# Ten buffers instead of eight for the expert loads of the first MoE block

### Which function is being tuned?

```python
N_EXPERTS, TOP_K, D_FF = 32, 4, 1024
# w_gate_up (1, 32, 1024, 2048), w_down (1, 32, 1024, 1024), float32

def run_block(args):
    tok, g, e = args
    xb = xf[tok]
    hgu = xb @ w_gu[e] + b_gu[e]
    glu, lin = jnp.split(hgu, 2, axis=-1)
    glu = jnp.minimum(glu, SWIGLU_LIMIT)
    lin = jnp.clip(lin, -SWIGLU_LIMIT, SWIGLU_LIMIT)
    act = glu * jax.nn.sigmoid(SWIGLU_ALPHA * glu) * (lin + 1.0)
    y = act @ w_down[e] + b_down[e]
    return y.astype(jnp.float32) * g[:, None]
```

### Which lines change?

In block 0, `expert_unit` gives unit `m` the buffer `m % 10`: 0 to 7 are the ring's, 8 is `extra`, 9 is `spare`. Before, units from 10 on went round the ring of eight alone. The wait for a place becomes `m - 9` uses for all units of block 0 from 10 on (before, that held up to 17, and `m - 7` from 18 on), so it differs for units 18 to 27. After block 0 each buffer of the ring has been filled three times (0, 10, 20 and so on); unit 4 of block 1 goes into the buffer that units 0, 10 and 20 had, with the wait that it had before, `24 * b + m - 7`. In the loop and in the last block the ring has eight buffers as before, with the order turned by two places. The wait of `gfin` is for unit 18 in `extra`.

```diff
         def expert_unit(b, m):
 
-            if isinstance(b, int) and m == 8:
-                return extra, extra_in, 16
-            if isinstance(b, int) and m == 9:
-                return spare[:, :], spare_in, 16
-            k = m if isinstance(b, int) and m < 8 else m - 2
-            slot = MOE_SLOT[k % 8]
-            return ring[:, slot, :], expert_in[slot], 48 * b + 16 * (k // 8 + 1)
+            if isinstance(b, int):
+                if m % 10 >= 8:
+                    return ((extra, extra_in), (spare[:, :], spare_in))[m % 10 - 8] + (16 * (m // 10 + 1),)
+                slot = MOE_SLOT[m % 10]
+                return ring[:, slot, :], expert_in[slot], 16 * (m // 10 + 1)
+            slot = MOE_SLOT[(m - 4) % 8]
+            return ring[:, slot, :], expert_in[slot], 48 * b + 16 * ((m - 4) // 8 + 1)
...
-                    sp.wait_ge(expert_used, 24 * b + (m - 9 if isinstance(b, int) and m <= 17 else m - 7))
+                    sp.wait_ge(expert_used, m - 9 if isinstance(b, int) else 24 * b + m - 7)
...
-            sp.wait_ge(expert_used, 9)
+            sp.wait_ge(expert_used, 19)
```

### Where does the old version spend its time?

The page is one execution under the profiler, slowest core; times in us unless marked ns, Lnnn a source line. Parts: engine busy times, 40 slices in busy tenths (PEclk is TensorE's granted clock), DMA queues, the critical chain, the costliest instruction groups (busy, mean ns, idle before and its releaser), DMA issues.

```text
span 1254.7 us, 15204 instructions
## 1 busy us (share of the span) xinstructions
PE 1212.2 (97%) x6150; PEld 591.8 (47%) x6150; DVE 426.5 (34%) x777; ACT 290.4 (23%) x475; POOL 20.4 (2%) x27
## 2 busy tenths in 40 slices
PE   8999999999999999999999999999999999999996
PEld 8989998988533333333333333333333333333332
DVE  6656557655322222222222223222222222222223
ACT  6796464554310000100100001000100000000002
POOL 1011002000000000000000000000000000000000
PEclk9999999999999999999999999999999999999999
DMA  9453445865798999999999999999999999999995
GB/s 337 169 186 125 150 177 201 299 262 202 294 431 354 427 427 427 427 428 429 427 428 430 429 427 427 431 428 427 429 430 427 428 430 429 427 427 431 427 426 217
DMA packets 56312, 455.98 MB, mean 363 GB/s; under 512 B 5072, under 2 KB 9552, under 8 KB 31696
## 3 DMA queue, kind: packets, MB, share of 16 engines
q1 hardware_dynamic: 56272, 455.41, 88.1%
HBM read 453.30 MB, written 1.05 MB: 362 GB/s over the span
## 4 chain that ended last, share of the span: by engine, by line
PE 72%; DMA 24%; DVE 2%; ACT 1%; issue 0%; SPq 0%; DVEq 0%; ACTq 0%
PE bank L906 25%; DMA ring<-in_w_gate_up 22%; PE bank L932 13%; PE bank L502 6%; PE bank L504 6%; PE bank L503 6%; PE bank L850 3%; PE bank L867 3%; PE bank L860 1%; DMA ring<-in_w_down 1%; PE bank L879 1%; PE bank L896 1%; PE bank L922 1%; DVE ring_split L1314 1%; PE bank L763 0%
## 5 line engine op out<-in xcount | busy, mean ns | idle before, releaser
L906 PE MATMUL bank<-ring,scr 128*64 128x512 f32 x2048 | 457.1, 596 | 22.1 <-DMA ring<-in_w_gate_up 20.6
L906 PEld LDWEIGHTS bank<-ring,scr 128*64 128x64 f32 x2048 | 139.8, 137 | 320.2 <-issue 261.8
L932 PE MATMUL bank<-ring,scr 128*64 128x512 f32 x992 | 226.5, 598 | 2.1 <-DMA ring<-in_w_down 2.0
L1685 DVE TENSOR_TENSOR xs<-bank,xs 128x512 f32<-128x512 f32 x128 | 82.3, 685 | 358.5 <-PE bank L867 358.4
L1217 ACT ACTIVATE scr<-scr 128x512 f32<-128x512 f32 x32 | 20.2, 630 | 561.4 <-DVE scr L1708 561.4
L932 PEld LDWEIGHTS bank<-ring,scr 128*64 128x64 f32 x992 | 65.9, 136 | 121.1 <-issue 114.6
L1314 DVE TENSOR_TENSOR ring_split<-ring,ring_split 128x1024 fp32r<-128x1024 f32 x88 | 106.2, 1221 | 47.4 <-ACT ring_split L986 46.5
L986 ACT ACTIVATE ring_split<-ring 128x1024 fp32r<-128x1024 f32 x88 | 92.2, 1060 | 67.9 <-PE bank L504 61.6
L1708 DVE TENSOR_SCALAR scr<-bank 128x512 f32<-128x512 f32 x32 | 22.1, 691 | 222.6 <-PE bank L906 222.6
L502 PE MATMUL bank<-hT_split,ring_split 128*128 128x256 f32 x320 | 91.1, 285 | 0.3
L503 PE MATMUL bank<-xn_split,ring_split 128*128 128x256 f32 x320 | 90.2, 282 | 0.0
(11 more groups left out here) (244 smaller groups left out, 1014.0 us busy)
## 6 DMA issues: line engine op xcount, KB each, us to landing
ring<-in_w_gate_up SPq DMA_DIRECT2D x128, 2048.0 KB, 30.0
ring<-in_w_down SPq DMA_DIRECT2D x62, 2048.0 KB, 32.5
ring<-in_w_in SPq DMA_DIRECT2D x9, 2048.0 KB, 8.3
ring<-in_w_mem_kv SPq DMA_DIRECT2D x4, 2048.0 KB, 8.3
ring<-in_w_out SPq DMA_DIRECT2D x2, 2048.0 KB, 8.8
ring<-in_w_mem_q SPq DMA_DIRECT2D x2, 2048.0 KB, 8.1
ring<-in_w_mem_o SPq DMA_DIRECT2D x2, 2048.0 KB, 7.9
ring<-in_w_in SPq DMA_DIRECT2D x4, 512.0 KB, 7.3
```

The lines of the kernel that those rows point to most:

```text
L906: ins = pe.matmul(bank[k // 2][SLOTS * (k % 2):SLOTS * (k % 2) + SLOTS, :], xe[:, (j + 1) % 2, 2 * (q % 2) + r, q // 2, :], w[:, r, HALF * ...
L932: ins = pe.matmul(bank[2][SLOTS * h:SLOTS * h + SLOTS, :], actT[:, P * r + SLOTS * q:P * r + SLOTS * q + SLOTS], w[:, r, HALF * h:HALF * h ...
L1685: ins = dve.tensor_tensor(part, bank[b + h][:, :], part, ALU.add)
```

### How long did it take before?

| what | value |
|---|---|
| time, median of 3 | 1257.45 us (1256.85 to 1257.73) |
| profiled execution, own time | 1256.44 us |
| its span | 1254.7 us |
| TensorE (PE) busy | 1212.2 us, 97% |
| VectorE (DVE) busy | 426.5 us, 34% |
| ScalarE (ACT) busy | 290.4 us, 23% |
| HBM read | 453.30 MB, 362 GB/s over the span |
| L906 idle before, released by gate_up loads | 20.6 us, 20 times |
| L932 idle before, released by down loads | 2.0 us, 2 times |
| gate_up loads | 128 of 2048 KB, median 30.0 us from issue to landing |
| down loads into the ring | 62 of 2048 KB, median 32.5 us |
| down loads into extra and spare | 1 each, 14.2 and 12.4 us |

### What happened to the run time?

The kernel needs nearly the same time, 0.21% less.

The changed kernel takes 1255.2 us (median; 1253.57 to 1257.37) against 1257.7 us of the kernel before, both measured again side by side. The ratio is 0.9979, 95% interval 0.9973 to 0.9984: faster by 2.6 us, with 2.0 to 3.4 us inside the interval. The profiled execution has a span of 1251.8 us.

A forecast was written before the change was run, and what follows sets the result against it. The stream of expert loads on the full DMA engines was taken to set the end: 5.6 us won, less 1.8 and 0.6 lost, gives 3.2, so 1257.45 - 3.2, about 1254.3 us, range 1252.8 to 1256.7.

The forecast's parts named there:

- one term too small: At the return to eight buffers: unit 30, issued at 436.71 us, flows from 438.5, after 28 and 29 finish; 0.6 us lost.
- the end follows the stream of expert loads: Whole kernel: a step of six loads costs 29.4 us, TensorE needs 27.9, so the load stream's end sets the end.
- this hole close whole: At 372 to 384 us: unit 18 waits for use 9, not 11, so the idle stretch goes; 5.6 us won.
- the first piece: At the return to eight buffers: unit 28, issued at 426.34 us, lets flow resume only near 428.1; 1.8 us lost.
- The step that failed: Behind 426 us: flow resumes near 428.1, with units 28 and 29 done by 437.9 and only unit 30's 0.6 us lost.
- Slower by six units in a row: At the return to eight: units 28 to 33 each pay 1.8 us, 10.8 against 5.6 won; about 1262.7 us; slower 0.04.
- no change: Holes after 426 us twice as large as estimated would leave the time within 0.2%; chance 0.28.
- 1.7 us or more to spare: Units after unit 30: each has its place in the ring in time, by at least this margin, so no further loss.

### Why was the prediction right, with one term too small?

**What sets the end.** The prediction said that the end follows the stream of expert loads, not TensorE. The profile after bears it out: between 600 and 1200 us the stream runs at 428 GB/s in both kernels (windows of before, then of after), from 806 us on (833 us in the changed kernel) TensorE waits for a load in every step, and the 2.7 us by which the stream was ahead from 450 us on arrived as 2.6 us of time (interval 2.0 to 3.4).

```profile
600.00:1200.00 600.00, 580.38 (x2597) 195.14 (x2595) 144.79 (x293) 55.15 (x102) 0.00 (x0) 1.00 1.01 428
```

```profile
600.00:1200.00 600.00, 582.44 (x2611) 196.31 (x2609) 145.37 (x293) 55.17 (x102) 0.00 (x0) 1.00 1.01 428
```

By the Trainium skill, page "DMA: Bandwidth & Descriptors", section "Where 436 GB/s comes from", the 16 SBUF ports give 435.2 GB/s together. The trace agrees: the stream runs just under it, at 427 to 430 GB/s over 800 us. The same section puts the HBM side of one core near 358 GB/s as the limit of such loads; here, in a kernel that runs on one core, the loads come at 428 GB/s, and the measurement decides.

**What the change wins.** Ahead of the change the stream stood idle for 5.6 us between 372 and 384 us (227 instead of 428 GB/s), since unit 18 was to go where unit 10 had been and waited for its use. The prediction had this hole close whole; it did, with 427 GB/s in that stretch and a stream 5.5 us ahead. This is the main cause of the measured gain: with the ten buffers and the new order kept, but the old waits put back for units 18 to 27, the hole was back (5.6 us) and the kernel took 1258.16 us, ratio 1.0001 (0.9992 to 1.001). With only units 18 and 19 early it won 1.5 us, behind a new hole of 3.9 us.

**What the return to eight costs.** The prediction had 2.4 us given back right behind the written-out block, in two pieces: 1.8 us of restart, as unit 28 is issued when the queue has just run empty, and a gap of 0.6 us before unit 30, which is issued late. That the return costs stream time, and where, was right, and the first piece was 1.7 us. The second was too small: from 430 to 444 us the stream lost 0.3 + 0.9 = 1.1 us, not 0.6. So the sum was 5.5 - 2.8 = 2.7 us where 3.2 was predicted.

The step that failed takes the stream as flowing at 428 GB/s from the moment at which unit 28 flows, but for that one gap. It did not: units 29 and 30 landed 5.4 and 5.5 us after the unit ahead of each (the middle of the 16 parts in which a load's landing is told), where the stream takes 4.9, although unit 29 was issued at 430.73, 3.1 us before unit 28 landed. Windows of the changed kernel:

```profile
424.00:426.00 2.00, 2.00 (x12) 0.54 (x8) 0.00 (x0) 0.00 (x0) 0.00 (x0) 1.00 1.02 434
434.00:436.00 2.00, 2.00 (x12) 0.72 (x10) 0.87 (x4) 0.00 (x0) 0.00 (x0) 1.00 1.03 385
436.00:438.00 2.00, 2.00 (x12) 0.71 (x10) 0.00 (x0) 0.00 (x0) 0.00 (x0) 1.00 0.91 377
438.00:440.00 2.00, 2.00 (x12) 0.44 (x8) 0.00 (x0) 0.00 (x0) 0.00 (x0) 1.00 0.90 360
```

It is not enough to say that few units were outstanding: from 424 to 426 us unit 27 alone was, and moved at 434 GB/s. Some packets of 16 KB took up to 1.1 us from 434 to 437 us, against 0.61 us in the full stream. Why the stream stays uneven for two units after this restart, and did not after the hole of the kernel before (units 19 and 20 at 4.9 us each), stays open.

That the cost is the return itself was shown by moving it: with ten buffers for another 24 units, the stretch at 426 us ran at 430 GB/s, at the new return the stream lost 0.1 us, and the kernel took 1254.1 us (ratio 0.9964, 0.9951 to 0.9978). TensorE needs 27.7 us a step and the stream 29.4 us, so after four more steps some 7 us more of loads stand in the queue (an estimate, 4 x 1.7), and a late issue is not felt. The same written-out block with eight buffers took 1255.78 us, ratio 0.9979.

**The ways to slower and to no change.** Slower by six units in a row that each run the queue dry did not occur: the queue ran dry once, ahead of unit 28, and from 444 us on the stream is even at 428 GB/s. For no change the prediction named holes of twice its 2.4 us; but a loss of 3.0 us (5.5 - 2.5) would already have brought the gain down to 0.2%, and it was 2.8. So the measured gain, 0.21%, came out just beyond that bound. The prediction gave all later units 1.7 us or more to spare; by its own figures unit 31, issued at 440.14, flows from 441.9 and is wanted at 443.4, 1.5 us later.

### What carries over to other kernels?

Where the end follows a stream of loads, look for its holes by window, and price a deeper ring by the idle microseconds that it closes, minus those that open where the depth ends. Here the earlier issue of ten units won 5.5 us of stream and cost 2.8 us at the return to eight; the same return four steps later cost 0.1 us, since the compute was 1.7 us a step faster than the loads and the queue had filled. So a ring is best narrowed where several loads are already outstanding, and a wait that looks harmless (TensorE was fully busy all through the hole) can still be paid 450 us later.

### What was not expected of the hardware?

A stream that restarts from an empty queue costs more than its first byte. In the kernel before, unit 18 is issued at 381.16 us and its first packet starts at 382.14. Windows of before:

```profile
381.50:382.00 0.50, 0.50 (x6) 0.17 (x4) 0.00 (x0) 0.00 (x0) 0.00 (x0) 1.00 0.00 0
382.00:382.50 0.50, 0.50 (x4) 0.14 (x2) 0.00 (x0) 0.00 (x0) 0.00 (x0) 1.00 2.13 393
382.50:383.00 0.50, 0.50 (x4) 0.14 (x2) 0.00 (x0) 0.00 (x0) 0.00 (x0) 1.00 0.27 66
383.00:383.50 0.50, 0.50 (x4) 0.14 (x2) 0.00 (x0) 0.00 (x0) 0.00 (x0) 1.00 0.55 164
```

The first packet starts 1.0 us after the issue begins and 0.65 us after it ends (an issue takes 0.33 us). The first packets of 16 KB then take 0.9 to 2.1 us each, against 0.61 us in the full stream, and the flow is uneven for about a microsecond and a half, which makes 1.8 us of lost flow in all. By the Trainium skill, page "DMA: Bandwidth & Descriptors", section "Specifications", the first byte of a load issued by SyncE comes after about 0.6 us. The trace agrees, with 0.65 us, where the time is counted from the end of the issue.

The 16 parts of a load do not land together, and TensorE waits for the last. Between 600 and 1100 us the last part landed 1.9 to 2.0 us after the first in the kernel before and in the one with the old waits, 2.6 us in the changed kernel, and 3.1 to 3.5 us in the other three. So the leads that TensorE sees there are smaller than those of the bytes: 2.2 us for the changed kernel, not 2.7, and 1.2 us for the block written out with eight buffers, not 1.9. Between 1170 and 1220 us most of this goes: the last parts come 0.9 to 1.3 us sooner, against the kernel before, in the changed kernel and in the two with only units 18 and 19 early and with two blocks of ten, while the middle parts move by less than 0.3 us. In the block written out with eight it does not go (0.8 us at the end), though that kernel was 2.6 us faster by the median of its runs. No change of plan stands there, and the cause stays open. A difference of 1 us between two single profiles' ends therefore shows nothing; the timed rounds and the count of bytes do.
